# Maxima sent by ScalarE, the attention's gate products on VectorE, and retention's weights ahead of the mixed row's size

## The chip, the cores and the metric

The kernel runs on one core of a Trainium2 chip. The metric is the device time of one execution in microseconds (us), the median of three runs.

## What is computed

One inference step of a two-layer decoder trunk, for one prompt of 2048 tokens (width 1024) and eight sampled sequences of eight tokens. Each layer normalises its input, multiplies it by one wide projection (3592 columns) and feeds three groups of heads, whose outputs are gated, joined and projected back:

```python
u = rms_norm(x, norm_gain)
proj = jnp.einsum('btd,dc->btc', u, w_in).astype(f32)
...
h_m, C, n, m = mlstm(heads(mq, M_HEADS), heads(mk, M_HEADS), heads(mv, M_HEADS), i_pre, f_pre,
                     C0.astype(f32), n0.astype(f32), m0.astype(f32))
h_m = jax.nn.sigmoid(mo) * h_m
out_m = head_norm(h_m, m_gain, M_HEADS) * jax.nn.silu(mz)
...
h_r, S = retention(rope(heads(rq, R_HEADS), pos), rope(heads(rk, R_HEADS), pos),
                   heads(rv, R_HEADS), S0.astype(f32))
out_r = head_norm(h_r, r_gain, R_HEADS) * jax.nn.silu(rz)
...
out_a = h_a * jax.nn.silu(az)
mix = jnp.concatenate([out_m, out_r, out_a], axis=-1).astype(x.dtype)
x = x + jnp.einsum('btc,cd->btd', mix, w_out)
```

mLSTM is computed in chunks of 128 tokens with a running maximum `m_t` per head and token, which stabilises the exponentials; retention in the same chunks with fixed decays; the attention looks at a window of 128 keys. A final normalisation follows the second layer.

## The kernel before, in words

The work is written out by hand for each of the five engines, which meet only at semaphores: a producer adds to one, a consumer waits for its count. No scheduler reorders anything, so the order of the calls in `unit` is the order on the engine.

A layer has three stages. At its start the weights are scaled and split into two half-precision parts while the first chunk (128 tokens) and the samples are projected. Then come fifteen units, one a chunk from the second on: chunk 1, then a hardware loop over pairs of chunks, then two more; the last of them, called with `more` false, also prepares the output projection. Chunks 1 to 14 run the full unit, so there are 28 such units in the program. The third stage projects the mixed rows back and runs the samples' attention beside that.

In a unit TensorE projects the chunk `n` in eight blocks (`project_block`, L589; 24 products each) through two banks `J`. Between blocks it does the small products of mLSTM and retention for the same chunk, and the scores and values of the attention for the chunk before. ScalarE evacuates each block to `PB`, and takes the exponentials and logarithms. VectorE does everything else of size. GpSimd multiplies gates. SyncE issues all DMAs of a unit, in one queue.

The names and lines that matter (lines are those of the kernel before):

- `rows_scan` (VectorE, L2028 to L2037) makes the running maxima `rM` of the four mLSTM heads, four rows of 128. `spread_maxima` (SyncE, L790) waits for them, stores them to `maxima_d` in DRAM (L793), waits for the landing, and loads them back broadcast over all partitions into `EM`, in two DMAs (L796). `m_mask` (VectorE, L2052) subtracts `EM` from the mask, and ScalarE exponentiates it (`em`, L1538).
- `rows_exp` (ScalarE, L1518 to L1521) takes four small exponentials and copies of the same rows; VectorE's `rows_out` (L2042) waits for them. Behind it in ScalarE's queue stands `m_gate_exp` (L1529), for whose result VectorE waits in `gate_cap` (L1882).
- `split_probs` (VectorE, L1947 and L1948) writes the attention's probabilities as two half-precision parts. SyncE, in its order, then loads the rows of the next chunk (`next_x`, L814), and transposes the probabilities (`turn_probs`, L783); VectorE's `part_probs` (L1958) waits for the transposition.
- `a_gate` (GpSimd, L2485) multiplies the attention's gate, `ge[:, 768:1280]`, by its block of the projection; it follows the reciprocal of the gate (`gate_inverse`, L1890 and L1892 on VectorE). VectorE meanwhile goes on to `tokens` (L2047) and `rope` (L2060 to L2067).
- `a_mix` (GpSimd, L2490) multiplies the attention's output `mixa`, which VectorE's `values` (L1968) has written, by that gate. VectorE meanwhile goes on to `next_lo` (L1829) and `m_gated` (L2104).
- `mix_size` (VectorE, L1978 to L1984) finds the largest value of each mixed row, and from it a power of two; ScalarE's `mix_hi` (L1453) rounds the row with it, and only then takes the exponential of retention's gate (`gate_first`, L1420), for which VectorE's next `gate_inverse` (L1890) waits.
- `r_weights` (VectorE, L2141) multiplies retention's scores by the decays; TensorE's `r_out` (L1158) waits for it. `v_diff` (L2121 and L2124) follows it on VectorE.

## Time and profile before

| What | Value |
|---|---|
| Median of three runs | 1968.96 us (1968.64 to 1976.76) |
| The profiled execution, its own time | 1974.52 us |
| Its span, first to last instruction | 1972.7 us |
| Mean granted TensorE clock | 0.992 of full speed |
| TensorE matrix products busy | 1896.0 us (96%) |
| VectorE busy | 1655.3 us (84%) |
| ScalarE busy | 887.6 us (45%) |
| GpSimd busy | 319.3 us (16%) |

The times of the rows further down are counted from the start of that execution's span. An engine's busy time counts its instructions' own durations, so an instruction that stands still in the middle counts as busy. A bracket at the end of a row of a timeline tells how long the engine sat idle ahead of it, and which instruction ended that.

### The profile page before, as it was taken

The numbers are of one execution on the slowest core, as the hardware profiler recorded it, in microseconds if no ns is written. First come the engines' busy times: TensorE is split into PE (matmuls) and PEld (weight loads), VectorE is DVE, ScalarE is ACT, GpSimd is POOL, SyncE is SP. The second block draws the span as 40 slices with busy tenths as digits, with TensorE's granted clock in tenths as the row PEclk, the third lists the DMA queues.
The fourth block names the chain that finished last, engine by engine and source line by source line (L and its number), as shares of the span: only waits on it lengthen the run. The fifth ranks groups of instructions, "written<-read, shape, count | busy, mean of one in ns | idle before, by whom it ended". The sixth has DMA issues, their size and how long they took to land.

```text
span 1972.7 us, 38192 instructions
## 1 busy us (share of the span) xinstructions
PE 1896.0 (96%) x13790; PEld 1042.7 (53%) x13790; DVE 1655.3 (84%) x3999; ACT 887.6 (45%) x2342; POOL 319.3 (16%) x288
## 2 busy tenths in 40 slices
PE   6899999999999998999999999999999999999998
PEld 3555555555555555444455555555555555544443
DVE  7888888898988988765578888888988988888776
ACT  7844445444444446331266444444445444562100
POOL 3021111121111211030010111111211111111100
PEclk9999999999999999999999999999999999999999
DMA  9222222223222235896632223222232222448752
GB/s 338 65 47 68 57 56 56 56 67 71 56 56 56 56 69 141 174 278 166 197 137 62 62 67 68 56 56 56 56 68 61 66 57 56 113 132 189 165 150 97
DMA packets 321096, 192.50 MB, mean 98 GB/s; under 512 B 269000, under 2 KB 294665, under 8 KB 320845
## 3 DMA queue, kind: packets, MB, share of 16 engines
q1 hardware_dynamic: 305012, 159.69, 33.1%
q0 software_dynamic: 7424, 29.43, 4.2%
q10 hardware_dynamic: 8568, 2.18, 0.5%
q8 instruction: 56, 0.92, 0.2%
q14 instruction: 36, 0.29, 0.0%
HBM read 93.50 MB, written 41.13 MB: 68 GB/s over the span
## 4 chain that ended last, share of the span: by engine, by line
issue 36%; DVE 28%; PE 18%; POOL 9%; ACT 4%; DMA 4%; SPq 0%; POOLq 0%; DVEq 0%; ACTq 0%
PE J L1364 13%; POOL ST L2490 3%; DMA ST<-ST 2%; POOL ge L2485 2%; PE J L589 2%; DVE small L1978 2%; POOL ST L2481 2%; ACT W L573 1%; DVE sc_xr L1933 1%; DVE ST L1988 1%; DVE W L1932 1%; DVE small L1937 1%; POOL ge L2502 1%; DVE PB L2135 1%; DVE ge L1890 1%
## 5 line engine op out<-in xcount | busy, mean ns | idle before, releaser
L589 PE MATMUL J<-W,uT_mix 128*128 128x512 f16 (+2 forms) x3072 | 608.4, 355 | 6.6 <-DVE W L580 3.9
L589 PE MATMUL J<-W,x_mix 128*128 128x512 f16 (+2 forms) x3072 | 606.2, 354 | 7.5 <-DVE ST L1958 3.1
L589 PEld LDWEIGHTS J<-W,uT_mix 128*128 128x128 f16 x3072 | 292.6, 98 | 278.8 <-issue 13.0
L589 PEld LDWEIGHTS J<-W,x_mix 128*128 128x128 f16 x3072 | 293.7, 98 | 276.5 <-issue 13.3
L1483 ACT ACTIVATE PB<-J,out_scale 128x512 f32<-128x512 f32 (+2 forms) x224 | 131.5, 587 | 146.3 <-PE J L589 138.6
L1453 ACT ACTIVATE ST<-ST,small 128x1024 f16<-128x1024 f32 x32 | 36.7, 1148 | 188.0 <-DVE small L1984 188.0
L1364 PE MATMUL J<-W,EM_qkR_mix 128*128 128x512 f16 x480 | 115.3, 379 | 0.0
L2481 POOL TENSOR_TENSOR ST<-HH,ge 128x512 f32<-128x512 f32 x32 | 41.4, 1293 | 403.7 <-DVE HH L1921 403.7
L2490 POOL TENSOR_TENSOR ST<-ST,ge 128x512 f32<-128x512 f32 x32 | 67.8, 2118 | 222.7 <-DVE ST L1968 222.7
L1447 ACT ACTIVATE sc_xr<-sc_xr,small 128x128 f32<-128x128 f32 x256 | 98.5, 386 | 0.0
L1364 PE MATMUL J<-W,x_mix 128*128 128x512 f16 x400 | 97.9, 384 | 0.0
L1364 PE MATMUL J<-W,uT_mix 128*128 128x512 f16 x400 | 96.5, 380 | 0.0
L1538 ACT ACTIVATE EM_qkR_mix<-EM_qkR_mix,tok 128x128 f32<-128x128 f32 x128 | 40.9, 390 | 112.5 <-DVE EM_qkR_mix L2052 112.5
L2485 POOL TENSOR_TENSOR ge<-ge,PB 128x512 f32<-128x512 f32 x32 | 54.6, 1705 | 216.6 <-DVE ge L1892 216.6
L1958 DVE TENSOR_TENSOR ST<-ST,k 64x1024 f16<-64x1024 f16 x64 | 43.9, 686 | 41.4 <-DMA ST<-ST 40.9
L1364 PEld LDWEIGHTS J<-W,EM_qkR_mix 128*128 128x128 f16 x480 | 46.9, 98 | 55.3
L1890 DVE TENSOR_TENSOR ge<-ge,gr 128x512 f32<-128x512 f32 (+1 forms) x96 | 57.6, 600 | 10.4 <-ACT gr L1420 9.5
L2501 POOL TENSOR_TENSOR ge<-ge,PB 128x256 f32<-128x256 f32 x32 | 23.8, 744 | 253.7 <-DVE ge L1892 253.7
L1364 PEld LDWEIGHTS J<-W,x_mix 128*128 128x128 f16 x400 | 39.7, 99 | 47.3 <-issue 2.6
L1754 ACT ACTIVATE small_o<-small_o 128x1 f32<-128x1 f32 (+1 forms) x17 | 3.5, 203 | 135.3 <-DVE small_o L2394 135.2
L1364 PEld LDWEIGHTS J<-W,uT_mix 128*128 128x128 f16 x400 | 39.2, 98 | 46.0 <-issue 0.5
L1892 DVE SCALAR_TENSOR_TENSOR ge<-ge,gr 128x512 f32<-128x512 f32 (+1 forms) x96 | 59.8, 623 | 3.3
(481 smaller groups left out, 3433.6 us busy)
## 6 DMA issues: line engine op xcount, KB each, us to landing
W<-in_w_in POOLq DMA_DIRECT2D x8, 2048.0 KB, 10.1
mix_d<-ST SPq DMA_DIRECT2D x32, 512.0 KB, 2.6
sc_xr<-in_x_prompt SPq DMA_DIRECT2D x20, 512.0 KB, 5.2
sc_xr<-x SPq DMA_DIRECT2D x20, 512.0 KB, 5.2
ST<-in_w_in POOLq DMA_DIRECT2D x4, 2048.0 KB, 11.9
EM_qkR_mix<-maxima_d SPq DMA_DIRECT2D x64, 128.0 KB
W<-in_w_out SPq DMA_DIRECT2D x4, 2048.0 KB, 7.9
PB<-in_x_prompt SPq DMA_DIRECT2D x6, 512.0 KB, 4.3
```

What stands on the lines that cost most here:

```text
L589: mm = nc.tensor.matmul(out, stationary(k, a), moving[:, k, b, :], start=(k == 0 and n == 0), stop=(k == KT - 1 and n == 2))
L1364: mm = nc.tensor.matmul(J[n], of_tile[:, s, k, :], w[:, cols], start=(k == 0 and i == 0), stop=(k == KT - 1 and i == 2))
L1447: op = af(sc[:, h, :], sc[:, h, :], ACT.Exp, bias=mx[:, h:h + 1], accum_out=rs[:, h:h + 1])
L1483: return af(dst, src, ACT.Copy, scale=scale)
L1538: op = af(EM[:, slot(h), :], EM[:, slot(h), :], ACT.Exp, bias=tA[:, h:h + 1])
L1890: V.tensor_tensor(y, y, y0, ALU.mult).then_inc(E["gate_inverses"], 1)
L1892: V.scalar_tensor_tensor(y, y, 2.0, y0, ALU.subtract, ALU.mult, reverse0=True).then_inc(E["gate_inverses"], 1)
L1958: op = V.tensor_tensor(pT_tri[rows].rearrange("p s h c -> p (s h) c"), pT[rows, :, :, rows].rearrange("p s h c -> p (s h) c"), past, ALU.mult)
L1978: ms(V.tensor_reduce(mix_m, mixrow, AX.X, ALU.max, apply_absolute_value=True))
L2481: G.tensor_tensor(mixmr, HH, ge[:, 256:768], ALU.mult).then_inc(E["mixmr_ready"], 1)
L2485: G.tensor_tensor(ge[:, 768:1280], ge[:, 768:1280], PB[:, AZ:IN_COLS], ALU.mult).then_inc(E["gates_a"], 1)
L2490: G.tensor_tensor(mixa, mixa, ge[:, 768:1280], ALU.mult).then_inc(E["mixa_ready"], 1)
```

## The change

Three edits. SyncE's `spread_maxima` goes; ScalarE issues the same three DMAs from `rows_exp`, the store ahead of its four small operations and the two broadcasts behind them, with the wait for the store's landing between. In the loop's units `a_gate` and `a_mix` move from GpSimd to VectorE, the first between `tokens` and `rope`, the second behind `values`; the attention of a layer's last chunk, which runs in the output stage, keeps them on GpSimd. In the 28 full units `r_weights` moves ahead of `mix_size`.

```diff
-        def spread_maxima(sp, n):
-
-            sp.wait_ge(E["rows_scan"], keep(sp, n + 1))
-            sp.dma_start(maxima_d[:, :], rM).then_inc(E["m_spread"], 16)
-            sp.wait_ge(E["m_spread"], keep(sp, 48 * n + 16))
-            for o in range(2):
-                sp.dma_start(EM[:, 2 * o:2 * o + 2, :], maxima_d.rearrange("(i o) t -> o i t", o=2)[o].partition_broadcast(P)
-                             ).then_inc(E["m_spread"], 16)
-
...
                 keep_sample(p)
-                if p == (2 if layer else 3):
-                    spread_maxima(sp, N0)
                 if p == 3:
...
                 if more:
-                    spread_maxima(sp, n)
                     next_x(n, c, "p_ready", n)
...
                                      ).then_inc(w_out_loaded[i], 16)
-                    spread_maxima(sp, n)
                     sp.wait_ge(E["p_ready"], n)
...
             def rows_exp(n):
                 act.wait_ge(E["cleared"], 2)
                 act.wait_ge(E["rows_scan"], n + 1)
+                act.dma_start(maxima_d[:, :], rM).then_inc(E["m_spread"], 16)
                 af(rE2, rM, ACT.Exp, bias=mprev, scale=-1.0)
                 af(rE3, rmt, ACT.Exp, scale=-1.0)
                 cp(cA, rA)
                 af(rE4, rA, ACT.Exp, bias=nML).then_inc(E["rows_exp"], 1)
+                act.wait_ge(E["m_spread"], keep(act, 48 * n + 16))
+                for o in range(2):
+                    act.dma_start(EM[:, 2 * o:2 * o + 2, :],
+                                  maxima_d.rearrange("(i o) t -> o i t", o=2)[o].partition_broadcast(P)
+                                  ).then_inc(E["m_spread"], 16)
...
+            def a_gate(n):
+                dve.wait_ge(E["gate_inverses"], gate_turn(n - 1, "a", 2, 2))
+                V.tensor_tensor(ge[:, 768:1280], ge[:, 768:1280], PB[:, AZ:IN_COLS], ALU.mult).then_inc(E["gates_a"], 1)
+
+            def a_mix(n):
+                dve.wait_ge(E["o_read"], n)
+                dve.wait_ge(E["gates_a"], n)
+                V.tensor_tensor(mixa, mixa, ge[:, 768:1280], ALU.mult).then_inc(E["mixa_ready"], 1)
+
...
                 tokens(n)
+                a_gate(n)
                 rope(n, NBLK * n + 4)
...
                 values(n)
+                a_mix(n)
                 if more:
                     next_lo(dve, n + 1)
...
                     q_lo(n, NBLK * n + 7)
+                    r_weights(n)
                     mix_size(n, keep(dve, c - 1))
-                    r_weights(n)
                     v_diff(n, odd)
...
             def unit(n, c, odd, attn, more):
                 mr(n)
-                a_gate(n)
                 c_pool.begin(pool, n)
                 m_gate(n)
-                a_mix(n)
                 r_gate(n)
```

The diff shows calls; three places show what an engine's queue holds. First ScalarE's queue in a full unit, between the copy of mLSTM's turned keys and the exponential of its gate (`rowsP` and `rows` hold the small rows, `EM_qkR_mix` holds `EM`). Before:

```order
L1525 COPY qkM_wo<-T 128x512 [waits mqk_psum]
L1518 ACTIVATE rowsP<-rows,sm 4x128 [waits rows_scan,cleared]
L1519 ACTIVATE rowsP<-rows 4x128
L1520 COPY rowsP<-rows 4x128
L1521 ACTIVATE rowsP<-rows,sm 4x128
L1529 ACTIVATE ge<-PB 128x512 [waits proj_evac,mixmr_ready]
```

And now, with the lines of the changed kernel:

```order
L1518 COPY qkM_wo<-T 128x512 [waits mqk_psum]
L1505 DMA maxima_d<-rows 4x128 [waits rows_scan,cleared]
L1506 ACTIVATE rowsP<-rows,sm 4x128
L1507 ACTIVATE rowsP<-rows 4x128
L1508 COPY rowsP<-rows 4x128
L1509 ACTIVATE rowsP<-rows,sm 4x128
L1510 ISA
L1512 DMA EM_qkR_mix<-maxima_d 128x2x128 [waits m_spread]
L1512 DMA EM_qkR_mix<-maxima_d 128x2x128
L1522 ACTIVATE ge<-PB 128x512 [waits proj_evac,mixmr_ready]
```

The store has come ahead of the four small operations, and two broadcasts with a wait for `m_spread` stand between them and the gate's exponential.

Second SyncE's queue at the start of a unit (`sc_xr` takes the next chunk's rows, `ST` the probabilities). Before:

```order
L793 DMA maxima_d<-rows 4x128 [waits rows_scan]
L794 ISA
L796 DMA EM_qkR_mix<-maxima_d 128x2x128 [waits m_spread]
L796 DMA EM_qkR_mix<-maxima_d 128x2x128
L814 ISA [waits p_ready]
L814 DMA sc_xr<-in_x_prompt 128x1024
L783 DMA_TRANSPOSE ST<-ST 128x16x128
```

Now:

```order
L805 ISA [waits p_ready]
L805 DMA sc_xr<-in_x_prompt 128x1024
L783 DMA_TRANSPOSE ST<-ST 128x16x128
L810 REGISTER_ALU
L788 ISA [waits uT_ready]
```

The waits for `rows_scan` and `m_spread` and their three DMAs are gone from ahead of the load and the transposition.

Third VectorE's queue at the end of a full unit, from the queries' low parts on (`small` holds the size of the mixed row, `WR_nu_kt_xr` retention's weights). Before:

```order
L2135 SCALAR_TENSOR_TENSOR PB<-J,PB 128x4x64 [waits proj_evac]
L2135 SCALAR_TENSOR_TENSOR PB<-J,PB 128x4x64
L1978 TENSOR_REDUCE small<-ST 128x1 [waits mix_stored,mixa_ready,mixmr_ready]
L1979 TENSOR_SCALAR small<-small 128x1 [waits dve_mix]
L1980 TENSOR_SCALAR small<-small 128x1 [waits dve_mix]
L1981 ISA [waits dve_mix]
L1981 TENSOR_SCALAR tok_raw<-small 128x1
L1982 TENSOR_SCALAR small<-small 128x1
L1984 TENSOR_SCALAR small<-small 128x1 [waits dve_mix]
L2141 TENSOR_TENSOR WR_nu_kt_xr<-W,k 128x512 [waits rS_psum]
L2121 SCALAR_TENSOR_TENSOR EM_qkR_mix<-PB,v_scale,v 128x128
```

Now:

```order
L2138 SCALAR_TENSOR_TENSOR PB<-J,PB 128x4x64 [waits proj_evac]
L2138 SCALAR_TENSOR_TENSOR PB<-J,PB 128x4x64
L2144 TENSOR_TENSOR WR_nu_kt_xr<-W,k 128x512 [waits rS_psum]
L1980 TENSOR_REDUCE small<-ST 128x1 [waits mix_stored,mixa_ready,mixmr_ready]
L1981 TENSOR_SCALAR small<-small 128x1 [waits dve_mix]
L1982 TENSOR_SCALAR small<-small 128x1 [waits dve_mix]
L1983 ISA [waits dve_mix]
L1983 TENSOR_SCALAR tok_raw<-small 128x1
L1984 TENSOR_SCALAR small<-small 128x1
L1986 TENSOR_SCALAR small<-small 128x1 [waits dve_mix]
L2124 SCALAR_TENSOR_TENSOR EM_qkR_mix<-PB,v_scale,v 128x128
```

The product that waits for `rS_psum` has gone from behind the six small steps of `mix_size` to ahead of them.

## Rows read from the trace of the kernel before

**Rows 1.** The page's first part: engines' busy time, share, instructions.

```profile
PE 1896.0 (96%) x13790; PEld 1042.7 (53%) x13790; DVE 1655.3 (84%) x3999; ACT 887.6 (45%) x2342; POOL 319.3 (16%) x288
```

**Rows 2.** By stretch: us; busy us of PE, PEld, DVE, ACT, POOL; clock, DMA.

```profile
95.96:740.44 644.48, 633.23 (x4705) 357.64 (x4705) 574.74 (x1403) 304.07 (x837) 115.92 (x98) 1.00 0.26 59
602.74:648.62 45.88, 45.25 (x336) 25.61 (x336) 41.04 (x101) 21.81 (x61) 8.26 (x7) 1.00 0.25 60
```

**Rows 3.** TensorE's timeline in one unit: start us, us, engine, line, operation.

```profile
642.37 0.34 PE L1148 MATMUL W<-SR,EM_qkR_mix 64*128 64x64 f32 x4
648.62 0.69 PE L1158 MATMUL W<-PB,WR_nu_kt_xr 128*64 128x64 f32 x16 [0.63 <-DVE WR_nu_kt_xr L2141]
```

**Rows 4.** Waits: who <- for whom: us in total, times, longest us.

```profile
DVE ST L1958 <- DMA ST<-ST: 40.9, 31, 3.6
PE W L1158 <- DVE WR_nu_kt_xr L2141: 18.2, 28, 0.9
DVE sm L2042 <- ACT rowsP L1521: 15.4, 31, 0.5
```

**Rows 5.** Timeline, VectorE and GpSimd, that unit; last L2104: min/median/max ns.

```profile
624.06 0.69 DVE L1890 TENSOR_TENSOR ge<-ge,gr 128x512 f32<-128x512 f32 x1
625.55 1.74 POOL L2485 TENSOR_TENSOR ge<-ge,PB 128x512 f32<-128x512 f32 x1 [7.16 <-DVE ge L1892]
626.07 2.02 DVE L2063 TENSOR_TENSOR ST<-PB,ropet 128x256 f32<-128x256 f32 x2
642.22 2.24 POOL L2490 TENSOR_TENSOR ST<-ST,ge 128x512 f32<-128x512 f32 x1 [6.86 <-DVE ST L1968]
L2104 DVE TENSOR_TENSOR HH<-WR_nu_kt_xr,ge x32: 424/1494/1498, 99.5 to 1751.7; 128x256 f32<-128x256 f32 x32
```

**Rows 6.** Timeline of SyncE's queue, ScalarE and VectorE in that unit.

```profile
621.52 0.28 SPq L793 DMA_DIRECT2D maxima_d<-rows  x1
621.87 0.69 DVE L1948 SCALAR_TENSOR_TENSOR ST<-sc_xr,ST 128x512 f16<-128x512 f32 x1
622.70 0.89 SPq L796 DMA_DIRECT2D EM_qkR_mix<-maxima_d  x2
623.05 0.63 ACT L1529 ACTIVATE ge<-PB 128x512 f32<-128x512 f32 x1
623.71 0.43 DVE L1882 TENSOR_SCALAR ge<-ge 128x512 f32<-128x512 f32 x1 [0.32 <-ACT ge L1529]
623.81 0.35 SPq L814 DMA_DIRECT2D sc_xr<-in_x_prompt  x1
624.21 4.58 SPq L783 DMA_TRANSPOSE ST<-ST  x1
630.80 1.39 DVE L1958 TENSOR_TENSOR ST<-ST,k 64x1024 f16<-64x1024 f16 x2 [0.98 <-DMA ST<-ST]
```

**Rows 7.** Timeline of SyncE's and ScalarE's queues in the two output stages.

```profile
856.09 4.13 SPq L779 DMA_TRANSPOSE EM_qkR_mix<-mix_d  x1
856.71 0.56 ACTq L2889 DMA_DIRECT2D W<-ps_d  x1
857.00 0.24 ACT L2885 ACTIVATE PB<-PB 4x64 f32<-4x64 f32 x1
1834.74 0.29 ACTq L2889 DMA_DIRECT2D W<-ps_d  x1
```

**Rows 8.** Timeline of VectorE and ScalarE at the end of that unit.

```profile
645.85 1.21 DVE L1978 TENSOR_REDUCE small<-ST 128x1 f32<-128x1024 f32 x1
647.89 0.68 DVE L2141 TENSOR_TENSOR WR_nu_kt_xr<-W,k 128x512 f32<-128x512 f32 x1
648.01 1.15 ACT L1453 ACTIVATE ST<-ST,small 128x1024 f16<-128x1024 f32 x1 [5.70 <-DVE small L1984]
648.48 0.34 DVE L2121 SCALAR_TENSOR_TENSOR EM_qkR_mix<-PB,v_scale,v 128x128 f32<-128x128 f32 x1
649.49 0.42 DVE L1890 TENSOR_TENSOR ge<-ge,gr 128x256 f32<-128x256 f32 x1 [0.34 <-ACT gr L1420]
```

More of the change, by code:

```diff
@@ L1989, in mix_lo @@
                                        ).then_inc(E["mix_ready"], 1)
-            return gate_cap, gate_inverse, r_result, head_moments, head_scale, scores, split_probs, part_probs, values, mix_size, mix_lo
+            return (a_gate, a_mix, gate_cap, gate_inverse, r_result, head_moments, head_scale, scores, split_probs,
+                    part_probs, values, mix_size, mix_lo)
         def w_out_max(dve, layer, ks):
@@ L2017, in prompt_dve @@
             N0 = layer * CHUNKS
-            (gate_cap, gate_inverse, r_result, head_moments, head_scale, scores, split_probs, part_probs, values, mix_size,
-             mix_lo) = attention_dve(dve)
+            (a_gate, a_mix, gate_cap, gate_inverse, r_result, head_moments, head_scale, scores, split_probs, part_probs,
+             values, mix_size, mix_lo) = attention_dve(dve)
             rs_, mo = c_rows.step, c_mout.step
@@ L2330, in output_dve @@
             K0 = layer * TILES
-            (gate_cap, gate_inverse, r_result, head_moments, head_scale, scores, split_probs, part_probs, values, mix_size,
-             mix_lo) = attention_dve(dve)
+            (a_gate, a_mix, gate_cap, gate_inverse, r_result, head_moments, head_scale, scores, split_probs, part_probs,
+             values, mix_size, mix_lo) = attention_dve(dve)
             stats_o, aggr_o = small_o[:, 0:12], small_o[:, 12:14]
```

## The prediction

> **What bounds the kernel now.** The page's busy times come first [rows 1]: TensorE 96% of the span, VectorE 84%. That looks like a kernel bound by TensorE, and the second view, the busy time by stretch [rows 2], seems to say the same. The fourteen loop units of a layer take 644.48 us and TensorE is busy for 633.23 of it, so it lacks only 11.25 us, 0.80 us a unit. One unit of 45.88 us has 45.25 us of TensorE work. So whatever the change does, a unit cannot come down by more than about 0.65 to 0.8 us while its matrix products stay.
>
> Who waits for whom tells another story. TensorE's one stall in a unit stands ahead of retention's outputs, L1158: 0.63 us, released by VectorE's `r_weights` (L2141) [rows 3]. Over the program TensorE lost 18.2 us there in 28 waits [rows 4]. VectorE, however, never waits for TensorE in a unit. What ends its waits is ScalarE (L2042, 0.5 us each, 31 times [rows 4], and others alike) and the transposed probabilities, which a DMA brings (L1958, 40.9 us in 31 waits). ScalarE and that DMA wait for VectorE in their turn. This is a closed loop around VectorE, 45.88 us long, and TensorE's 0.63 us is only what its own shorter work leaves over. I take VectorE's loop, busy 41.04 us and waiting or stepping the rest [rows 2], as the bound, and cost each edit on that loop. To move `r_weights` forward then buys nothing by itself: TensorE would lose the same time elsewhere until the loop gets shorter.
>
> **The change part by part**, for one of the 28 units that the loop and its peeled neighbours make (chunks 1 to 14, two layers).
>
> *The attention's gate, `a_gate`.* VectorE gets one product of 128x512; its like, L1890, takes 0.69 us [rows 5]. In the kernel before GpSimd ran it for 1.74 us (L2485), and VectorE's rope product (L2063), which starts 0.5 us into it, seems to stand until it ends: the two 128x256 products take 2.02 us together. Alone such a product takes 0.42 us (the least of L2104, of the same shape [rows 5]). I take 1.07 us as given back, the value that the next edit shows; two times 0.42 would make it 1.18. Net -0.35 us, with the few hundredths that a wait on one's own last product costs.
>
> *The mixed row, `a_mix`.* The same sum. +0.69 us on VectorE; L2104 takes 1.49 us beside GpSimd's 2.24 us (L2490) and 0.42 us without it [rows 5], so 1.07 us comes back. Net -0.35 us. If neither collision were relieved, the two would cost +1.4 us together. I exclude that end, since the only GpSimd operation beside L2104 is the one that goes. `mix_size`, which used to wait for GpSimd's product, now follows VectorE's own.
>
> *SyncE no longer moves the maxima.* Before, it sends `rM` out (621.52), waits for the landing, issues two broadcasts (622.70, 0.89 us), then the next rows, and starts the transposition of the probabilities (L783) at 624.21 [rows 6]. Freed of the maxima it waits only for the probabilities, which VectorE has written by 622.56 (L1948), so that the load of the next rows starts then instead of at 623.81, and the transposition behind it 1.2 us sooner as well. VectorE's wait for that transposition, 0.98 us in this unit [rows 6] and 1.3 on average (40.9 us by 31 [rows 4]), can go. I take -1.1 us, between the two. The bounds are 0 and -1.3.
>
> Here a rule weighs against it. The Trainium skill (DMA: Bandwidth & Descriptors, "Issuing engines are not separate DMA queues") says that transfers issued by different engines run on the same 16 DMA engines and interleave, and that a second issuer saves only issue time. By that rule the transposition could land no sooner, and the sum below would lose some 0.5 us a unit. The 1.2 us that SyncE gains are issue and waiting time by the rows, so I keep -1.1 us.
>
> *ScalarE issues them.* The first send, 0.28 us on SyncE [rows 6], stands ahead of four small exponentials; that alone is hidden by the next wait, for the gate's exponential (L1529). The two broadcasts are queued ahead of that exponential. They can go when the first has landed, at 622.70 as before, and take 0.89 us or more, to 623.59; L1529 started at 623.05. VectorE already waits 0.32 us for it at the gate's cap [rows 6], so all of the delay, 0.54 us, falls on its loop. That is the lower bound. For an upper one there is a send of ScalarE's in the output stages: 0.29 us in the quiet, 0.56 us while SyncE was busy with a transposition of 4.13 us [rows 7]. Two sends that each lose 0.27 us make 1.08 us. In a unit the broadcasts do meet SyncE's transposition, so I take 0.9 us, nearer the upper. Small activations run on beside such a send (L2885 in the middle of it [rows 7]); therefore the four exponentials do not add to it. What is queued behind on ScalarE, the evacuation of the next projection, comes later by as much, but VectorE reads it only after the gate's reciprocals and `a_gate`.
>
> *Retention's weights sooner.* `r_weights` ends some 2 us earlier for TensorE (it takes the place of `mix_size`, from 645.85 to 647.89 [rows 8]). But today it stands between `mix_size` and the gate's reciprocal, and covers ScalarE's rounding of the mixed row (L1453, 1.15 us from 648.01), which ScalarE must finish before the exponential that VectorE waits for at 649.49 [rows 8]. Taken out, its 0.59 us (647.89 to 648.48) come ahead of `mix_size`, and the wait of 0.34 us grows by as much. Cost +0.6 us; a gain is excluded, since the chain from `mix_size` to that exponential is ScalarE's alone and does not get shorter.
>
> *Sum per unit:* -0.35 - 0.35 - 1.1 + 0.9 + 0.6 = -0.30 us. Twenty-eight units make -8.4 us. The last unit of each layer keeps its `r_weights` where it was and has the other terms, about -0.9 us, twice. In the first chunk of each layer ScalarE gets the same three sends; it then has waits of its own to swallow them, I take +0.2 us in all (bounds 0 and 2.4, two times 0.28 + 0.89). Together -10 us. The profiled execution took 1974.52 us, of which 1972.7 are the span; it stands 5.6 us above the median of the three runs, 1968.96. A shortened loop shortens both alike, so I forecast 1959 us.
>
> **The rivals.**
>
> *TensorE is the bound after all, or becomes it.* If the sends on ScalarE cost their lower bound, 0.54 us, the sum is -0.66 us and TensorE's own work stops it: its stall of 0.63 to 0.8 us a unit vanishes, 28 times, with the last units about -19 us, 1950 us. For it speaks that TensorE's stall names `r_weights` and nothing else; against it, that the sends meet a transposition.
>
> *The sends wait for SyncE's transposition, slower.* One place, ScalarE's queue between the exponentials and L1529; one price, the time that the second broadcast stands. The transposition's issue lasts 4.58 us [rows 6] and would now start at about 623.0. If the second broadcast had to wait for its end, at 627.6, L1529 would start some 5 us late instead of 0.9: +3.8 us a unit, +106 us, 2065 us. It decides from the point where the sends cost 1.2 us (no gain) or 1.55 us (slower by 0.35 us a unit, 0.5% of the whole). Against it stands that ScalarE's send of 0.56 us ended in the middle of a transposition of 4.13 us [rows 7]; for it, that this is one send of one shape. The Trainium skill (Perfetto Trace Analysis, "DMA Instruction — HWDGE (DVE, Sync)") says that the generator of descriptors is locked for exclusive use from one request until its descriptors are made. By that rule, read strictly, this rival is the forecast; the 0.56 us bears it out at most in part. Such a lock held for a piece of the transposition is what my 0.9 us allows.
>
> *The stall only moves.* If the transposition lands no sooner, the term of -1.1 shrinks to about -0.6, since VectorE arrives later by the sends less the gate's gain; the sum is +0.2 us, 1974 us.
>
> *That the change does not do what it says* can be left aside: TensorE's products for `r_weights` (the last of L1148, from 642.37 [rows 3]) are done some 3 us before VectorE gets there even with `r_weights` in front, at 645.85 [rows 8] less what the unit gains.
>
> **How the numbers follow.** A measurement of this kernel can tell 0.5%, 9.8 us, from no change; faster means under 1959.1, slower over 1978.8. The sum with its bounds (sends from 0.6 to 1.1 us, the DMA wait gone) runs from 1951 to 1965: 0.68, and I split it evenly, 0.34 faster and 0.34 same. TensorE bound, 1950: 0.12, faster. The stall that moves, 1966 to 1974: 0.08, same. Sends behind the transposition, wholly or in part: 0.12, slower. That gives faster 0.46, same 0.42, slower 0.12. The range goes from 1949, where TensorE's work stops every gain, to 1974, the case of the moved stall; above it lies little but the rival of the lock.
>
> **What would show each step.** In the profile of the changed kernel: the wait for L2141's successor gone from TensorE's line for retention's outputs, and a wait of about 0.3 us a unit at another place, most likely ahead of the scores, if VectorE's loop still bounds it; both collisions gone, so that the rope's first product and the gated row read 0.42 us; no wait for the transposed probabilities; VectorE's wait for the gate's exponential grown from 0.32 to about 1.2 us; the wait for the retention gate's exponential grown from 0.34 to about 0.9 us; ScalarE's two broadcasts 0.4 to 0.7 us each. The prediction is wrong if a unit takes less than 45.2 us or more than 46 us, if TensorE has no stall left, or if a broadcast stands behind a transposition for microseconds.

## The result, and the profile after

| | median | runs |
|---|---|---|
| kernel before, beside the change | 1971.69 us | 4, 1968.64 to 1976.76 |
| changed kernel | 1989.26 us | 4, 1983.83 to 1993.94 |
| ratio | 1.0072 | interval 1.0044 to 1.0099 |

The change makes the kernel slower, by 0.7%. The prediction had 1959 us, and at most 1974. The profiled execution of the changed kernel took 1983.83 us, its span is 1981.5 us, 8.8 us over the one before.

Page of the kernel after: busy times, then the costliest steps of the chain that ended last.

```profile
PE 1898.8 (96%) x13790; PEld 1047.2 (53%) x13790; DVE 1631.1 (82%) x4059; ACT 884.1 (45%) x2342; POOL 200.3 (10%) x228
...
PE J L1351 12%; DMA EM_qkR_mix<-maxima_d 7%; DVE sc_xr L1935 2%; DVE W L1934 2%; DVE ge L1883 2%; DVE small L1939 2%; DVE small L1980 2%; DMA ST<-ST 2%; ACT W L573 1%; ACT EM_qkR_mix L1531 1%; ACT gr L1407 1%; DVE WR_nu_kt_xr L2088 1%; DVE ST L1990 1%; DVE ST L1822 1%; DVE ST L1970 1%
```

VectorE is busy 24 us less than before [rows 1], and yet the kernel is longer. The second row names what the chain now runs through: the landing of `EM`, the broadcast maxima, with 7% of the span. No term of the prediction has it.

By stretch, the fourteen loop units of layer 0 and of layer 1: first the stretch and its length, then each engine's busy time.

```profile
96.19:743.76 647.57, 634.58 (x4705) 359.33 (x4705) 562.64 (x1427) 301.79 (x836) 60.34 (x70) 1.00 0.27 59
...
1071.25:1716.36 645.11, 633.76 (x4705) 359.36 (x4705) 563.10 (x1429) 302.36 (x836) 60.34 (x70) 1.00 0.26 59
```

Against [rows 2] the loop of layer 0 is 3.1 us longer (644.48 before), with TensorE's work as it was and VectorE's 12.1 us less. VectorE waits instead. Its groups by line in this stretch show for what, of before and then of after (busy us, mean ns; behind the second bar, idle us ahead of it and what ended the idle time).

```profile
L1890 DVE TENSOR_TENSOR ge<-ge,gr 128x512 f32<-128x512 f32 (+1 forms) x42 | 25.5, 607 | 4.8 <-ACT gr L1420 4.4
...
L1958 DVE TENSOR_TENSOR ST<-ST,k 64x1024 f16<-64x1024 f16 x28 | 19.2, 686 | 16.8 <-DMA ST<-ST 16.7
...
L1882 DVE TENSOR_SCALAR ge<-ge 128x512 f32<-128x512 f32 (+1 forms) x42 | 16.0, 380 | 4.5 <-ACT ge L1529 4.5
...
L2052 DVE TENSOR_TENSOR EM_qkR_mix<-k,EM_qkR_mix 128x512 f32<-128x512 f32 x14 | 9.6, 684 | 0.0
...
L2042 DVE COPY sm<-rows 4x1 f32<-4x1 f32 x14 | 2.0, 141 | 7.1 <-ACT rowsP L1521 7.1
```

```profile
L1883 DVE TENSOR_TENSOR ge<-ge,gr 128x512 f32<-128x512 f32 (+1 forms) x42 | 25.5, 607 | 14.4 <-ACT gr L1407 14.4
...
L1960 DVE TENSOR_TENSOR ST<-ST,k 64x1024 f16<-64x1024 f16 x28 | 19.1, 683 | 0.2
...
L1875 DVE TENSOR_SCALAR ge<-ge 128x512 f32<-128x512 f32 (+1 forms) x42 | 15.9, 379 | 11.5 <-ACT ge L1522 11.5
...
L2055 DVE TENSOR_TENSOR EM_qkR_mix<-k,EM_qkR_mix 128x512 f32<-128x512 f32 x14 | 9.7, 691 | 10.5 <-DMA EM_qkR_mix<-maxima_d 10.4
...
L2045 DVE COPY sm<-rows 4x1 f32<-4x1 f32 x14 | 2.0, 142 | 11.4 <-ACT rowsP L1509 11.4
```

Fourteen units, so by unit: the transposed probabilities (`ST`) -1.19 us; ScalarE's small rows and gate exponential (`sm`, `ge` capped, both behind the sends) +0.31 and +0.50; the reciprocals' wait for the exponential `gr` +0.69; and the mask, L2052 before and L2055 now, +0.75 where nothing was. With -0.86 us of busy time the sum is +0.19 us a unit, 2.7 us in the stretch, against the 3.1 seen.

The collisions are gone. VectorE's products by form, the same stretch:

```profile
L2066 DVE TENSOR_TENSOR ST<-PB,ropet 128x256 f32<-128x256 f32 x28 | 11.8, 422 | 1.5
...
L2107 DVE TENSOR_TENSOR HH<-WR_nu_kt_xr,ge 128x256 f32<-128x256 f32 x15 | 6.3, 417 | 0.0
```

The rope's half products take 0.42 us each (one pair took 2.02 before [rows 5]), the gated row 0.42 us (1.49), for 0.69 us each of the two added products.

TensorE's waits over the program:

```profile
PE W L1017 <- DVE SR L1905: 8.4, 19, 0.6
...
PE J L589 <- DMA uT_mix<-ST: 4.8, 11, 0.6
```

None stands ahead of retention's outputs any more (18.2 us there before [rows 4]); it waits for VectorE ahead of the scores, and for the transposed next rows.

One unit of the changed kernel, in rows of SyncE, ScalarE and VectorE (start, duration):

```profile
486.43 0.34 SPq L805 DMA_DIRECT2D sc_xr<-in_x_prompt  x1
486.82 4.12 SPq L783 DMA_TRANSPOSE ST<-ST  x1
...
485.27 0.27 ACTq L1505 DMA_DIRECT2D maxima_d<-rows  x1
...
486.47 0.43 ACTq L1512 DMA_DIRECT2D EM_qkR_mix<-maxima_d  x1
...
486.92 0.48 ACTq L1512 DMA_DIRECT2D EM_qkR_mix<-maxima_d  x1
487.51 0.63 ACT L1522 ACTIVATE ge<-PB 128x512 f32<-128x512 f32 x1 [0.48 <-issue]
...
487.06 0.14 DVE L2045 COPY sm<-rows 4x1 f32<-4x1 f32 x1 [0.81 <-ACT rowsP L1509]
...
488.17 0.43 DVE L1875 TENSOR_SCALAR ge<-ge 128x512 f32<-128x512 f32 x1 [0.77 <-ACT ge L1522]
...
493.64 0.69 DVE L2055 TENSOR_TENSOR EM_qkR_mix<-k,EM_qkR_mix 128x512 f32<-128x512 f32 x1 [0.80 <-DMA EM_qkR_mix<-maxima_d]
...
494.66 1.38 DVE L1960 TENSOR_TENSOR ST<-ST,k 64x1024 f16<-64x1024 f16 x2
```

ScalarE stores the maxima at 485.27 and sends the broadcasts at 486.47 and 486.92, 1.2 us behind the store, as SyncE did [rows 6]. In the middle SyncE, now free of the maxima, issues the 512 KB load of the next rows (486.43) and the transposition. VectorE waits 0.81 us for the small rows, 0.77 for the gate's exponential, and then stands 0.80 us ahead of the mask, until the broadcasts have landed at 493.6. When it gets to the transposed probabilities (494.66), they are there.

What the transfers do is in the DMA view, from issue to landing (KB each, median us). The stretch of layer 0's loop, before, then after:

```profile
sc_xr<-in_x_prompt SPq DMA_DIRECT2D x14, 512.0 KB, 5.2
...
ST<-ST SPq DMA_TRANSPOSE x14, 6.6
```

```profile
sc_xr<-in_x_prompt SPq DMA_DIRECT2D x14, 512.0 KB, 4.1
...
ST<-ST SPq DMA_TRANSPOSE x14, 7.1
```

The transposition is issued 1.1 us sooner (1.55 us behind the store of the maxima, 2.69 before [rows 6]) and takes 0.5 us longer. Packets, megabytes and share of the 16 engines by queue, in the unit above, from 489.50 to 493.20 (q1 is SyncE's queue, q10 ScalarE's):

```profile
q1 hardware_dynamic: 2109, 0.64, 84.8%
q10 hardware_dynamic: 537, 0.26, 26.2%
```

Nearly all of the broadcasts' packets go out only here, some three microseconds after their issue, while SyncE's queue moves the end of the load and the transposition.

### The profile page after: what moved, and what is told of

Same layout as the page of the kernel before. It is cut to its first block, busy times and chain, and to the rows that moved or that the text cites. A ratio compares the mean times of both kernels' runs of the same rounds, so it can differ in the third digit from the quotient of the medians.

```text
span 1981.5 us, 38174 instructions
## 1 busy us (share of the span) xinstructions
PE 1898.8 (96%) x13790; PEld 1047.2 (53%) x13790; DVE 1631.1 (82%) x4059; ACT 884.1 (45%) x2342; POOL 200.3 (10%) x228
## 4 chain that ended last, share of the span: by engine, by line
DVE 52%; PE 16%; DMA 11%; issue 10%; ACT 9%; ACTq 1%; DVEq 1%; POOL 0%; SPq 0%
PE J L1351 12%; DMA EM_qkR_mix<-maxima_d 7%; DVE sc_xr L1935 2%; DVE W L1934 2%; DVE ge L1883 2%; DVE small L1939 2%; DVE small L1980 2%; DMA ST<-ST 2%; ACT W L573 1%; ACT EM_qkR_mix L1531 1%; ACT gr L1407 1%; DVE WR_nu_kt_xr L2088 1%; DVE ST L1990 1%; DVE ST L1822 1%; DVE ST L1970 1%
## 5 line engine op out<-in xcount | busy, mean ns | idle before, releaser
L589 PEld LDWEIGHTS J<-W,x_mix 128*128 128x128 f16 x3072 | 293.6, 98 | 280.6 <-issue 16.8
L2506 POOL TENSOR_TENSOR ge<-ge,PB 128x256 f32<-128x256 f32 x32 | 23.8, 745 | 520.3 <-DVE ge L1885 520.3
L2511 POOL TENSOR_TENSOR ge<-ge,PB 128x256 f32<-128x256 f32 x32 | 23.5, 733 | 479.2 <-DVE ge L1885 479.2
L1425 ACT ACTIVATE small<-small 128x8 f32<-128x8 f32 x32 | 6.7, 209 | 130.9 <-DVE small L1917 130.9
L1875 DVE TENSOR_SCALAR ge<-ge 128x512 f32<-128x512 f32 (+1 forms) x96 | 36.3, 378 | 32.2 <-ACT ge L1522 31.4
```

The lines of the kernel that those rows point to most:

```text
L589: mm = nc.tensor.matmul(out, stationary(k, a), moving[:, k, b, :], start=(k == 0 and n == 0), stop=(k == KT - 1 and n == 2))
```

## The experiments

Three edits, so first each alone and in pairs; then the landing; then the rest. Ratios are to the kernel before on the same chip, with the 95% interval.

**Each edit alone, in pairs, and the change again.** The diffs are pieces of the change's own: `w_only` has the `r_weights` line, `sends_only` the moved DMAs, `gates_only` `a_gate` and `a_mix`; `all_but_w` is sends and gates; `gates_w` and `sends_w` are the other pairs.

- `w_only`: 

> The kernel before with the third edit alone: retention's weights ahead of the mixed row's size. Theory (VectorE's loop bounds; the weights were the cover of ScalarE's rounding of the mixed row): VectorE's wait for the exponential of retention's gate grows by 0.60 us a unit, as it did in the changed kernel, 28 times, so +17 us over the kernel before, with TensorE's wait ahead of retention's outputs gone and the same time lost by it elsewhere. Rival (TensorE bounds a unit, its wait of 0.63 us was real): -18 us. Second rival (the wait grows but is made up at a later wait of VectorE in the same unit): within 3 us of the kernel before.


- `sends_only`: 

> The kernel before with the second edit alone: ScalarE issues the store and the two broadcasts of the maxima. Theory (terms as in the changed kernel: wait for the transposed probabilities -1.16, ScalarE's sends +0.79, wait for the broadcasts ahead of the mask between +0.2 and +0.56, since GpSimd's gate still holds VectorE 0.35 us longer before it gets there): -0.2 to +0.2 us a unit, -5 to +5 us. Rival (the broadcasts come too late only because VectorE is sooner at the mask with its own gate product; then no wait at the mask here): -0.37 us a unit, -10 us. Second rival (sends on ScalarE are the whole loss of the change): over +8 us.


- `gates_only`: 

> The kernel before with the first edit alone: the attention's gate and mixed row on VectorE. Theory: both collisions go, 0.35 us each, but the gate's gain lies ahead of VectorE's wait for the transposed probabilities, whose time SyncE sets, and goes into it (1.3 us to about 1.65 us); the mixed row's gain stays: -0.35 us a unit, -10 us. Rival (the wait for the transposition is itself set by VectorE's own earlier steps, so both gains stay): -0.65 us a unit, down to TensorE's work, -18 us. Second rival (TensorE bounds): within 3 us.


- `all_but_w`: 

> The changed kernel with retention's weights back behind the mixed row's size. Theory: the 0.60 us a unit come back, -17 us against the changed kernel, about 1972, the time of the kernel before. Rival (TensorE's wait ahead of retention's outputs returns and bounds): within 4 us of the changed kernel, 1984 to 1990.


- `gates_w`: 

> The kernel before with the gates on VectorE and the weights forward, SyncE sends the maxima. Theory (edits add up: -3.5 and +20): +16 us over the kernel before, 1986 to 1991, VectorE's wait for retention's exponential 0.94 us a unit and its wait for the transposition 1.7 us. Rival (the weights cost less where TensorE is nearly the bound): +10 us or less.


- `sends_w`: 

> The kernel before with ScalarE sending the maxima and the weights forward, GpSimd keeps the gates. Theory (edits add up: +4 and +20): +24 us over the kernel before, 1994 to 2000. Rival (ScalarE's sends and its rounding of the mixed row get in each other's way): over +30 us.


- `change_again`: 

> The changed kernel itself once more, with more runs. Theory (edits add up: sends and gates -4, weights +20): +16 us over the kernel before, 1986 to 1990. Rival (its profiled run is typical, the upper runs are not): +9 us, 1980 to 1984.

| Kernel | median us | ratio, interval |
|---|---|---|
| `w_only` | 1992.31 | 1.0101, 1.0078 to 1.0124 |
| `sends_only` | 1976.84 | 1.0024, 1.0007 to 1.0040 |
| `gates_only` | 1969.19 | 0.9985, 0.9969 to 1.0000 |
| `all_but_w` | 1968.60 | 0.9968, 0.9952 to 0.9985 |
| `gates_w` | 1986.26 | 1.0062, 1.0044 to 1.0079 |
| `sends_w` | 1998.99 | 1.0121, 1.0101 to 1.0141 |
| `change_again` | 1987.40 | 1.0073, 1.0047 to 1.0098 |

The edits add up roughly, and six of the seven came out about as the theory had them; `gates_only` brought some 3 us of the 10 expected. The weights cost 0.77 to 1.04% whatever stands beside them (15 to 20 us); the gates gain 0.15 to 0.56% (3 to 11 us); the sends cost or gain 0.24% at most. In `w_only` the cost is where the prediction put it. VectorE's wait over the program (us in total, times, longest):

```profile
DVE ge L1890 <- ACT gr L1420: 26.2, 28, 0.9
```

9.5 us in 28 waits became 26.2: +0.60 us a unit. TensorE, freed ahead of retention's outputs, gives the time back ahead of the scores, where it hardly waited before (layer 0's loop):

```profile
PE W L1030 <- DVE SR L1903: 14.7, 12, 1.5
```

In `gates_only` VectorE's busy time falls from 574.74 to 563.38 us in the loop, and the loop only from 644.48 to 641.62. The wait for the transposition took most of the rest, 24.0 us where it was 16.8. SyncE's queue sets its landing, and VectorE, sooner there, waits longer. The theory had this for one of the two gains (0.35 us a unit); the wait took 0.51:

```profile
L1967 DVE TENSOR_TENSOR ST<-ST,k 64x1024 f16<-64x1024 f16 x28 | 19.2, 686 | 24.0 <-DMA ST<-ST 23.8
```

`change_again` gives the size of the new wait's swing. Its two loops, and the mask's group in each; then the mask's group in the second loop of the changed kernel's first profile:

```profile
97.16:740.65 643.49, 633.68 (x4705) 359.18 (x4705) 562.54 (x1427) 302.44 (x836) 60.29 (x70) 1.00 0.27 59
1065.05:1717.12 652.07, 635.44 (x4705) 358.60 (x4705) 563.15 (x1427) 301.74 (x836) 60.31 (x70) 1.00 0.27 58
```

```profile
L2055 DVE TENSOR_TENSOR EM_qkR_mix<-k,EM_qkR_mix 128x512 f32<-128x512 f32 x14 | 9.7, 690 | 6.5 <-DMA EM_qkR_mix<-maxima_d 6.3
...
L2055 DVE TENSOR_TENSOR EM_qkR_mix<-k,EM_qkR_mix 128x512 f32<-128x512 f32 x14 | 9.7, 693 | 14.5 <-DMA EM_qkR_mix<-maxima_d 14.5
```

```profile
L2055 DVE TENSOR_TENSOR EM_qkR_mix<-k,EM_qkR_mix 128x512 f32<-128x512 f32 x14 | 9.7, 692 | 7.3 <-DMA EM_qkR_mix<-maxima_d 7.0
```

Four loops of the same program have 6.5, 7.3, 10.5 and 14.5 us of waiting ahead of the mask and last 643.49, 645.11, 647.57 and 652.07 us: 8.0 us more of the wait go with 8.6 us more of the loop. The mean is 9.7 us a loop, 0.69 us a unit, 19.4 us in 28 units. The swing also fits the spread of the changed kernel's runs (1978.58 to 2000.81 here), and a profile with less of the wait than the median execution may be why the two profiles differ by 8.8 us alone.

**The load out of the broadcasts' way.**

```diff
-                sp.dma_start(x_next, x_rows[bass.ds(after_row, CHUNK), :]).then_inc(E["x_loaded"], 16)
+                sp.dma_start(x_next[0:8], x_rows[bass.ds(after_row, 8), :]).then_inc(E["x_loaded"], 16)
+                if turn:
+                    turn_probs(sp)
+                rest = keep(sp, (c + 1) * CHUNK + 8)
+                sp.dma_start(x_next[8:CHUNK], x_rows[bass.ds(rest, CHUNK - 8), :]).then_inc(E["x_loaded"], 16)
```

The counts of the load's semaphore are doubled with it.

- `after_turn_first`, the changed kernel with it: 

> The changed kernel, but SyncE loads only eight of the next chunk's 128 rows ahead of the transposition of the probabilities and the other 120 behind it, so that the 512 KB load no longer runs beside the broadcasts. Theory (the broadcasts land late because the load of the next rows, which SyncE now issues 1.15 us sooner, at the same time as ScalarE's broadcasts, interleaves with them): the broadcasts' last packet comes some 1.7 us sooner, VectorE's wait ahead of the mask (0.56 us a unit) and the one for the next gate's exponential (0.15) go, no wait for the transposition returns: -0.7 us a unit, -19 us, about 1970. Rival (it is the transposition, now 1.2 us sooner too, that the broadcasts share the engines with; it starts even earlier here): the wait at the mask stays or grows, 1986 to 1995. Second rival (VectorE's wait goes but another takes its place in the same unit): the wait at the mask is gone and the time is within 4 us of the changed kernel.


- `all_but_w_turn_first`: 

> The same order of SyncE's loads in the changed kernel with retention's weights back behind the mixed row's size. Theory: VectorE's loop loses the 0.64 us at the mask and the 0.15 us behind it, but TensorE has only 0.31 us of waiting left in a unit there, so it becomes the bound: -0.3 us a unit, -8 us against the same kernel without the new order (1968.6), about 1960. Rival (the late broadcasts are the transposition's doing): 1966 to 1975.

`after_turn_first` took 1964.18 us, ratio 0.9953 (0.9936 to 0.9969), some 25 us less than the change, where 19 were expected. In the loop of layer 0, 637.91 us long against 647.57, VectorE waits neither for the mask's broadcasts nor for the probabilities:

```profile
L1965 DVE TENSOR_TENSOR ST<-ST,k 64x1024 f16<-64x1024 f16 x28 | 19.1, 684 | 0.2
...
L2060 DVE TENSOR_TENSOR EM_qkR_mix<-k,EM_qkR_mix 128x512 f32<-128x512 f32 x14 | 9.6, 685 | 0.0
```

`all_but_w_turn_first` took 1953.59 us, 0.9902 (0.9881 to 0.9922), a gain twice the expected 8 us; its loop is 633.02 us with TensorE busy for 631.53, so TensorE bounds it. Both runs fit the theory that the earlier load delays the broadcasts; the next run narrowed it.

**The same early load, all from SyncE.**

```diff
             sp.dma_start(maxima_d[:, :], rM).then_inc(E["m_spread"], 16)
+            next_x(n, c, "p_ready", n)
             sp.wait_ge(E["m_spread"], keep(sp, 48 * n + 16))
```

- `before_load_early`: 

> The kernel before with one thing moved on SyncE: the next rows' load goes between the store of the maxima and the broadcasts, so that it is issued about as early as in the changed kernel, while SyncE still sends everything. Theory (the broadcasts land late wherever the 512 KB load is issued no later than they are, whoever issues them): VectorE gets a wait for the broadcasts ahead of the mask, where the kernel before has none, of 0.2 to 0.6 us a unit; the transposition starts some 0.3 us sooner, so the wait for it shrinks by that and by the new wait ahead of it; the time about as before, 1966 to 1976. Rival (the delay comes from ScalarE's own DMA queue): no wait at the mask.

It took 1952.53 us, 0.9890 (0.9863 to 0.9918), a time that stood in neither expectation. The load goes out as early as in the changed kernel, and there is hardly a wait at the mask (L2053). The early load alone does no harm, against the theory; the rival, that ScalarE's own queue has a part in it, was right:

```profile
L1959 DVE TENSOR_TENSOR ST<-ST,k 64x1024 f16<-64x1024 f16 x28 | 19.2, 684 | 1.0 <-DMA ST<-ST 0.8
...
L2053 DVE TENSOR_TENSOR EM_qkR_mix<-k,EM_qkR_mix 128x512 f32<-128x512 f32 x14 | 9.6, 685 | 0.2 <-DMA EM_qkR_mix<-maxima_d 0.2
```

So it takes both: a large load in front, and the broadcasts on another queue than the load and the transposition. In `after_turn_first` the broadcasts run beside the transposition too, with only 32 KB of the load in front, and VectorE does not wait for them. Whether the load alone would delay them, with no transposition behind it, no run shows. On SyncE's queue the load, the broadcasts and the transposition come in that order, and the broadcasts are issued ahead of the transposition. On ScalarE's queue they share the engines with the load's rest and then with the transposition. The Trainium skill (DMA: Bandwidth & Descriptors, "Queues, rings and completion order") says that SyncE and ScalarE have one ring each on every one of the 16 DMA engines, and that an engine takes descriptors in a ring's order; the two runs agree with that: 0.2 us of waiting at the mask in fourteen units on the one queue, 10.5 on two.

Why it is also faster than before stands in the DMA view of the same stretch, the next rows and the transposition:

```profile
sc_xr<-in_x_prompt SPq DMA_DIRECT2D x14, 512.0 KB, 3.8
...
ST<-ST SPq DMA_TRANSPOSE x14, 5.4
```

The load lands in 3.8 us instead of 5.2 and the transposition in 5.4 instead of 6.6, both issued as before or sooner. VectorE's 16.8 us of waiting go, and the loop stops at TensorE's own work.

**The order alone, and with the gates.**

```diff
             for o in range(2):
+                if o and more:
+                    sp.wait_ge(E["p_ready"], keep(sp, n))
...
-                    next_x(n, c, "p_ready", n)
                     turn_probs(sp)
+                    next_x(n, c, "p_ready", n)
```

- `before_turn_first`: 

> The kernel before with SyncE's order alone changed: maxima, transposition of the probabilities, then the next rows' load. Theory: VectorE's wait for the transposition (1.16 us a unit) falls to between 0.1 and 0.75 us; the loop is shorter by that until TensorE's 0.65 us are used up: -0.4 to -0.65 us a unit, -11 to -18 us, 1955 to 1962. Rival (TensorE's wait ahead of retention's outputs isn't VectorE's loop but a chain of its own): no change, within 4 us.


- `gates_turn_first`: 

> The gates on VectorE alone, SyncE keeps the maxima, but issues the transposition of the probabilities right behind the broadcasts and the next rows' load behind it. Theory: VectorE's wait for the transposition (1.69 us in the kernel with the gates alone) falls by the 0.4 us of the earlier issue and by up to 1 us more for the load's packets no longer ahead of it; TensorE has 0.37 us a unit left and bounds then: -0.35 us a unit, -10 us against the gates alone (1969), about 1959. Rival (the transposition is bound by its own issue of 4.6 us and its own packets): the wait falls by 0.4 us alone, 1959 to 1962 as well, told apart by the wait that is left, 1.3 us against 0.3 us. Second rival (the next rows now land late): a wait ahead of the next chunk's statistics, over 1969.

1952.85 us, 0.9898 (0.9881 to 0.9914), and 1952.55 us, 0.9887 (0.9871 to 0.9904): both below what was expected, since the loop lost 0.82 us a unit, all that TensorE lacked in it [rows 2], and not 0.65. The wait for the probabilities that is left with the gates is 0.06 us a unit, against the rival's 1.3. In `before_turn_first` the transposition lands 4.7 us after its issue, and the loop of layer 0 reaches TensorE's work:

```profile
97.36:730.38 633.02, 631.54 (x4704) 357.74 (x4705) 572.18 (x1404) 305.20 (x839) 109.98 (x98) 1.00 0.26 60
```

TensorE, busy for 631.54 of 633.02 us, is the bound; the gates on VectorE then add nothing. Four kernels end at 1952.5 to 1953.6 us, and the two simplest change only the order in which SyncE issues three transfers, with the wait for the probabilities moved along.

**What the weights cover.** On ScalarE the exponential of retention's gate goes ahead of the rounding of the mixed row, without and with the weights forward.

```diff
-                    mix_hi(n)
                     gate_first(n, "r")
+                    mix_hi(n)
```

- `w_gate_first`: 

> The kernel before with retention's weights moved forward, and on ScalarE the exponential of retention's gate ahead of the rounding of the mixed row. Theory (the weights were the cover of that rounding; without it VectorE waits 0.94 us a unit for the exponential): the wait goes to 0.1 us or less, -0.85 us a unit against the weights alone, -22 to -24 us, 1967 to 1971, and no lower than TensorE's work. Rival (VectorE waits for the exponential for another reason, its own late cap of the gate): the wait stays near 0.9 us, 1989 to 1995. Second rival (the rounding, now later, is awaited in its turn by VectorE's low part of the mixed row): a wait there instead, over 1980.


- `gate_first_only`: 

> The kernel before with only ScalarE's two instructions swapped, the exponential of retention's gate ahead of the rounding of the mixed row. Theory: VectorE's wait of 0.34 us a unit goes, -9.5 us, about 1963, and TensorE's wait ahead of retention's outputs falls from 0.65 to 0.3 us. Rival: no change within 4 us.

`gate_first_only`: 1967.58 us, 0.9959 (0.9944 to 0.9974), the wait gone, about as expected. `w_gate_first`: 1982.93 us, 1.0044 (1.0029 to 1.0059), half of the gain expected. The exponential is not waited for any more, but another wait took its place (layer 0's loop):

```profile
L1890 DVE TENSOR_TENSOR ge<-ge,gr 128x512 f32<-128x512 f32 (+1 forms) x42 | 25.4, 605 | 0.4
...
L2128 DVE SCALAR_TENSOR_TENSOR dv<-EM_qkR_mix,dv 128x128 f16<-128x128 f32 x13 | 5.6, 428 | 6.8 <-ACT dv L1558 6.8
```

The rounding stands ahead of ScalarE's part of the value change (`dv`) in either order; VectorE, no longer held at the gate, gets there sooner and waits 0.5 us a unit for that. The weights cover all of ScalarE's chain behind the size, not one instruction of it. My theory missed this. Its second rival had the time (over 1980) and another wait in the exponential's place, but named the low part of the mixed row for it, where there is none.

**The last unit of a layer.** In the changed kernel's profile, ScalarE's queue and VectorE's gate cap there:

```profile
763.46 0.27 ACTq L1505 DMA_DIRECT2D maxima_d<-rows  x1
...
768.79 0.89 ACTq L1512 DMA_DIRECT2D EM_qkR_mix<-maxima_d  x2
769.78 0.63 ACT L1522 ACTIVATE ge<-PB 128x512 f32<-128x512 f32 x1 [4.57 <-issue]
...
770.44 0.43 DVE L1875 TENSOR_SCALAR ge<-ge 128x512 f32<-128x512 f32 x1 [4.86 <-ACT ge L1522]
```

The store at 763.46 lands 5 us later, beside the two 2 MB loads of the output weights, and ScalarE stands for it, with VectorE's cap behind (0.3 us before). `after_last_by_sp` leaves these two units' maxima to SyncE:

```diff
-                rows_exp(n)
+                rows_exp(n, more)
```

- `after_last_by_sp`: 

> The changed kernel, but in each layer's last unit SyncE sends the maxima as before. Theory (there ScalarE stands 4.57 us for the landing of the store, beside the two 2 MB loads of the output weights, which SyncE used to wait out): that wait goes, each last unit is 0.6 to 2 us shorter (55.05 and 54.35 us in the changed kernel), 1 to 4 us in all, 1985 to 1988, which the times alone can hardly tell; the row and the two units' lengths tell it. Rival: the last units are as long as in the changed kernel.

1980.01 us, 1.0035 (1.0019 to 1.0052). The last units took 54.91 and 53.78 us (55.05 and 54.35): 0.7 us less in one profile each, where 0.6 to 2 us were expected in each of the two. VectorE's wait at the gate cap is back at 0.3 us, but the broadcasts now end a wait of 4.1 us ahead of the mask (2.8 in layer 1), where the changed kernel has none in these units:

```profile
L2068 DVE TENSOR_TENSOR EM_qkR_mix<-k,EM_qkR_mix 128x512 f32<-128x512 f32 x1 | 0.7, 693 | 4.1 <-DMA EM_qkR_mix<-maxima_d 4.1
```

The store takes some 5 us to land there whoever sends it, and VectorE meets the delay at another place; the kernel before too has waits of 1.3 and 2.4 us at the mask there. The times differ by more, but the intervals of the two ratios overlap and the mask's wait in the loop swings by that much, so what the edit is worth stays open.

## Why the prediction was wrong

*Bound.* Right. VectorE's loop bounds the kernel before: in `w_only` TensorE's stall ahead of retention's outputs goes and the kernel gets slower; shorten VectorE's loop, and TensorE's work is what is left, 45.2 us a unit, as the four fast kernels show.

*Gates.* Right as costs on VectorE: both collisions went, two half products and the gated row at 0.42 us each, for two times 0.69 us, and VectorE's busy time fell by 0.86 us a unit where 0.70 was forecast. But the sum took them whole, 20 us in 28 units, and the four comparisons have 3 to 11. With the gates alone most of the gain goes into the wait for the transposition.

*The transposition.* The forecast -1.1 us a unit was read off the issue, and the wait did go (-1.19). Only some 0.6 us of that is an earlier landing: issued 1.1 us sooner, the transposition took 0.5 us longer. The rest is VectorE coming later, by the sends and the mask. The Trainium skill's rule (DMA: Bandwidth & Descriptors, "Issuing engines are not separate DMA queues"), which the prediction set aside, says that a second issuer saves only issue time and that the transfers share the same engines; the trace agrees in the main: the 1.1 us gained in issue came with 0.5 us more for the transposition and a new wait of 0.69 us a unit for the broadcasts. That the transposition could land no sooner, as the prediction read the rule, it does not show: 0.6 us are left.

*The sends.* Right in size: +0.81 us, forecast 0.9. The place was partly missed: the forecast had all of it at the gate's exponential, grown to 1.2 us; that wait grew to 0.8, and the one for the small rows, where the store's 0.28 us was taken as hidden by the next wait, by 0.31. They waited for no transposition: the second was issued in 0.48 us, inside SyncE's 4.12 us. The Trainium skill (Perfetto Trace Analysis, "DMA Instruction — HWDGE (DVE, Sync)") has the generator of descriptors locked from a request until all its descriptors are made; a ScalarE that is held for the whole of SyncE's request is not what this row shows. (The 2065 us of that rival add its 106 us to the forecast of 1959; they are counted against the kernel before, so about 2074 was meant by its terms.)

*The weights.* Right: +0.60 us a unit, at the place named.

The end of a unit after, VectorE's rows and then ScalarE's; before, the weights stood behind the size, and the wait was 0.34 us [rows 8]:

```profile
509.47 0.68 DVE L2144 TENSOR_TENSOR WR_nu_kt_xr<-W,k 128x512 f32<-128x512 f32 x1
...
513.70 0.43 DVE L1883 TENSOR_TENSOR ge<-ge,gr 128x256 f32<-128x256 f32 x1 [0.94 <-ACT gr L1407]
...
512.22 1.15 ACT L1440 ACTIVATE ST<-ST,small 128x1024 f16<-128x1024 f32 x1 [6.19 <-DVE small L1986]
```

*The step that failed* is the sentence "They can go when the first has landed, at 622.70 as before", which went on to cost the two broadcasts as issue time alone. They did go as before. That they land later, because a 512 KB load and a transposition now run beside them from another queue, was never costed, and the mask was on no list of waits. VectorE waits there 0.69 us a unit on the mean of four loops, 19.4 us in 28 units. The same omission stands behind the gates' term, which the sum counted whole: with the sends in, VectorE's earlier arrival is met by the wait at the mask (5.3 us in layer 0's loop of `sends_only`, 10.9 in that of `all_but_w`, though the wait swings by as much between runs). The kernel with that wait taken away and all three edits in, `after_turn_first`, took 1964.18 us, inside the range on record; its order of SyncE's transfers is another one too, so this is no proof of the other terms.

The wait does not explain the 30 us between forecast and result one to one, since the other terms together came out some 0.2 us a unit better than forecast: the four loops are 0.18 us a unit longer than before, with 0.69 us more at the mask, and the forecast was -0.30. In `change_again`, whose profiled execution (1986.63 us) lies near the median, both loops together are 6.5 us longer than before, where the forecast had 28 units 8.4 us shorter; the two last units are 5.4 us longer, where it had 1.8 us less. That is 22 of the 30 us. Another 2.7 us are the kernel before itself, 1971.69 beside the change where the forecast started from 1968.96. Where the remaining 5 or 6 us went stays open.

Of the rivals, the stall that only moves came nearest: +0.2 us a unit in its sum and in the rows. That the numbers agree is luck: it had -0.6 us for the transposition and nothing at the mask, where the rows have -1.19 and +0.75, and its 1974 us are 15 short of the result; and the chance of a slower kernel lay all on the rival of the lock, for which there is no sign.

## What to carry to other kernels

When transfers are moved to another queue or made sooner, cost each by its landing, not by its issue: list who waits for every transfer that runs beside, and how much slack each has. A gain of an engine ahead of a landing that it waits for is only worth what the landing gains. And before work is moved to another engine, try the order within the queue: here it was worth 20 us, and the whole change lost some 15.

## What was not expected of the hardware

The time of the same three transfers depends on their order in one queue. With the load behind the broadcasts and ahead of the transposition, it lands in 5.2 us and the transposition in 6.6; with the load first 3.8 and 5.4; with the load last the transposition takes 4.7. The transposition's own issue on SyncE, the same instruction, takes 4.6 us (median of fourteen) in the first case, 3.8 and 3.0 in the others. What in the engines makes the order dear was not tried.
